# Low parts of split operands: some of the subtractions move from VectorE to GpSimd

### What does this kernel compute?

```python
def sq_relu_mlp(h, w_up, w_down):
    u = jax.nn.relu(h @ w_up)
    return (u * u) @ w_down

x = x + diff_attention(rms_norm(x, attn_norm_g[0]), ...)
x = x + sq_relu_mlp(rms_norm(x, mlp_norm_g[0]), mlp_w_up[0], mlp_w_down[0])
k_sh, v_sh = shared_kv(x, kv_norm_g, w_kv, kv_k_norm_g)
x = x + swa_sink_attention(rms_norm(x, attn_norm_g[1]), ..., k_sh, v_sh)
x = x + sq_relu_mlp(rms_norm(x, mlp_norm_g[1]), mlp_w_up[1], mlp_w_down[1])
```

### Which lines change?

GpSimd makes some of the low parts that VectorE made: refills 1, 3, 5, 11 and 13 of the fourteen of each slice; slots 5 and 6 of units 2 and 3 at the start of each MLP; and pieces t = 3 and 1 of block columns 28, 29 and 30 of the first MLP's result. They are counted by semaphores of their own (`op_split_pool`, `b_split_pool`), and the waits that read the old counts are renumbered. TensorE's first projections wait for one low piece per chunk instead of two. Three semaphores for constants become one.

```diff
+POOL_SLOTS = (5, 6)
+POOL_REFILLS = (1, 3, 5, 11, 13)
+POOL_LOWS = 2 * len(POOL_SLOTS) + SLICES * len(POOL_REFILLS)
+LOWS = SPLITS - POOL_LOWS
...
@@ GpSimd, segment(seg)
+                def unit_lows(slot):
+                    for u in (2, 3):
+                        pool.wait_ge(op_hi, unit_splits(seg, u, slot))
+                        minus(x_part(slot, u, 1), quad[u % 2][:, slot, :], x_part(slot, u, 0).bitcast(F32))\
+                            .then_inc(op_split_pool, 1)
+
+                def refill_lows(s, hs):
+                    for h in hs:
+                        pool.wait_ge(op_hi, refill_splits(seg, s, h))
+                        minus(refill_place(h, 1), refill_place(h, 1).bitcast(F32), refill_place(h, 0).bitcast(F32))\
+                            .then_inc(op_split_pool, 1)
+
+                def last_lows(n):
+                    for t in (3, 1):
+                        i, half, _ = FINAL[t]
+                        c, cols = 2 * (n % 4) + i, slice(HALF * half, HALF * (half + 1))
+                        pool.wait_ge(b_hi_done, 4 * (n % 4) + (0, 3, 2, 1).index(t) + 1)
+                        minus(b_lo[:, c, cols], xT[:, c, cols], b_hi[:, c, cols].bitcast(F32)).then_inc(b_split_pool, 1)
+
                 for n in range(NP):
                     if n:
                         sum_weights(n, 0)
+                    else:
+                        unit_lows(POOL_SLOTS[0])
+                    s, at = divmod(n - NU, 4)
+                    if s >= 0 and at < 2:
+                        refill_lows(s, POOL_REFILLS[3:] if at else POOL_REFILLS[:2])
                     sum_weights(n, 1)
+                    if n == 0:
+                        unit_lows(POOL_SLOTS[1])
+                    if s >= 0 and at == 0:
+                        refill_lows(s, POOL_REFILLS[2:3])
                     if seg == 0 and n > NP - 4:
                         if n == NP - 3:
                             clear()
                         last_squares(n - 1)
                 if seg == 0:
+                    for n in range(NP - 4, NP - 1):
+                        last_lows(n)
                     last_squares(NP - 1)
...
@@ VectorE, segment(seg)
                 def refill_lo(s, h):
+                    if h in POOL_REFILLS:
+                        return
...
-                    if k < 4:
+                    if k < 4 and 3 + k not in POOL_SLOTS:
                         for u in (2, 3):
                             unit_lo(u, 3 + k)
...
                         if k in (218, 220, 222):
-                            for t in (0, 3, 2, 1):
+                            for t in (0, 2):
                                 last_lo(NP - 4 + (k - 218) // 2, t)
...
@@ TensorE
-                        pe.wait_ge(op_split, refill_splits(seg, (n - NU) // 4, 2 * slot + 1))
+                        for h in (2 * slot, 2 * slot + 1):
+                            pe.wait_ge(*refill_low(seg, (n - NU) // 4, h))
...
-                            pe.wait_ge(b_split, 2 * k + 2 if k < KC - 2 else 14)
+                            pe.wait_ge(b_split, k + 1)
```

More of the change, by code:

```diff
@@ L329, in trunk @@
         u_dram = nc.dram_tensor("u_dram", [NU, P, 7, HALF], F32, kind="Internal").ap()
-        const_in, made, made2, made3 = sem("const_in"), sem("made"), sem("made2"), sem("made3")
+        const_in, made = sem("const_in"), sem("made")
         small_mm, sinks_done, lam_exp = sem("small_mm"), sem("sinks_done"), sem("lam_exp")
@@ L357, in trunk @@
         x_parked = [sem(f"x_parked{i}") for i in range(2)]
-        op_hi, op_split = sem("op_hi"), sem("op_split")
+        op_hi, op_split, op_split_pool = sem("op_hi"), sem("op_split"), sem("op_split_pool")
         wq_in = [sem(f"wq_in{i}") for i in range(2)]
@@ L365, in trunk @@
         xT_in = [sem(f"xT_in{i}") for i in range(KC)]
-        y_added, x_kept, b_hi_done, b_split = sem("y_added"), sem("x_kept"), sem("b_hi_done"), sem("b_split")
+        y_added, x_kept, b_hi_done, b_split, b_split_pool = (
+            sem("y_added"), sem("x_kept"), sem("b_hi_done"), sem("b_split"), sem("b_split_pool"))
         ss_sum, r2_diag, r2_made = sem("ss_sum"), sem("r2_diag"), sem("r2_made")
@@ L452, in refill_splits, with unit_low, refill_low @@
             return SPLITS * seg + 28 + 14 * s + h + 1
+        def unit_low(seg, unit, slot):
+            if unit < 2:
+                return op_split, LOWS * seg + 7 * unit + slot + 1
+            if slot in POOL_SLOTS:
+                return op_split_pool, POOL_LOWS * seg + 2 * POOL_SLOTS.index(slot) + unit % 2 + 1
+            return op_split, LOWS * seg + 14 + 2 * slot + unit % 2 + 1
+        def refill_low(seg, s, h):
+            n_pool = len(POOL_REFILLS)
+            earlier = sum(x < h for x in POOL_REFILLS)
+            if h in POOL_REFILLS:
+                return op_split_pool, POOL_LOWS * seg + 2 * len(POOL_SLOTS) + n_pool * s + earlier + 1
+            return op_split, LOWS * seg + 28 - 2 * len(POOL_SLOTS) + (14 - n_pool) * s + h - earlier + 1
         def refill_place(h, part):
@@ L671, in segment @@
                         u = (i + 1) // 2
-                        sp.wait_ge(op_split, unit_splits(seg, u - 2, 6))
+                        sp.wait_ge(*unit_low(seg, u - 2, 6))
                         load_unit(u)
@@ L813, in _ @@
             pool.affine_select(out=ident[:, :], in_=ident[:, :], compare_op=ALU.not_equal, fill=1.0, base=0,
-                               pattern=[[-1, P]], channel_multiplier=1).then_inc(made2, 1)
+                               pattern=[[-1, P]], channel_multiplier=1).then_inc(made, 1)
             def neg_distance(dist, junk, n, base, masks):
@@ L830, in neg_distance @@
                 return last
-            neg_distance(dist_a[:, :], p0[1][:, :], S, S - P, [(slice(0, CH), slice(S - CH, S))]).then_inc(made3, 1)
+            neg_distance(dist_a[:, :], p0[1][:, :], S, S - P, [(slice(0, CH), slice(S - CH, S))]).then_inc(made, 1)
             def norm_steps(out, vec, n):
@@ L1322, in up_read @@
                     if n < 2:
-                        act.wait_ge(op_split, unit_splits(seg, 2 + n, (0, 4, 6, 3)[m]))
+                        act.wait_ge(*unit_low(seg, 2 + n, (0, 4, 6, 3)[m]))
                     elif m == 0:
@@ L1498, in _ @@
             act.wait_ge(x_kept, 16 * 4)
-            act.wait_ge(b_split, 16)
+            act.wait_ge(b_split, 10)
+            act.wait_ge(b_split_pool, 6)
             act.wait_ge(pz, 2)
@@ L1570, in constants @@
                 dve.wait_ge(const_in, 16 * CONSTS)
-                dve.wait_ge(made2, 1)
+                dve.wait_ge(made, 3)
                 nc.vector.tensor_tensor(lam_pr[:, 0:1], lam_in[:, 0:1], lam_in[:, 1:2], ALU.mult)
@@ L1625, in first_head @@
                     dve.wait_ge(x_stored[i], 2 * 16)
-                dve.wait_ge(made3, 1)
+                dve.wait_ge(made, 4)
             def split_panel(panel):
@@ L2143, in transpose_x @@
                 last.then_inc(x_tr, 1)
-            pe.wait_ge(made2, 1)
+            pe.wait_ge(made, 3)
             for n in range(KC):
@@ L2424, in segment @@
                     if n >= NU and n % 4 == 0:
-                        pe.wait_ge(op_split, refill_splits(seg, (n - NU) // 4, 2 * slot + 1))
+                        for h in (2 * slot, 2 * slot + 1):
+                            pe.wait_ge(*refill_low(seg, (n - NU) // 4, h))
                     for kp in range(4):
                         if n == 0:
-                            pe.wait_ge(op_split, unit_splits(seg, kp, slot))
+                            pe.wait_ge(*unit_low(seg, kp, slot))
                         cols = slice(P * kp, P * (kp + 1))
@@ L2457, in project @@
                 if isinstance(job, int) and job == 0 and s == 4:
-                    pe.wait_ge(b_split, 16)
+                    pe.wait_ge(b_split, 10)
+                    pe.wait_ge(b_split_pool, 6)
                 for k in range(KC):
```

### Where does the old version spend its time?

One profiled execution on the slowest core, in us unless ns is written; L12 is line 12 of the kernel. 1 busy time (PEld: TensorE's weight loads), 2 busy tenths in 40 slices (PEclk: granted clock), 3 DMA queues, 4 the chain that ended last, 5 costly groups with the idle time before them and its releaser, 6 DMA issues.

```text
span 2224.9 us, 34714 instructions
## 1 busy us (share of the span) xinstructions
PE 2156.0 (97%) x11580; PEld 1852.0 (83%) x11580; DVE 1551.2 (70%) x2989; ACT 1137.6 (51%) x2427; POOL 768.0 (35%) x1225
## 2 busy tenths in 40 slices
PE   7999999988999999999999999999999999999998
PEld 6999999977878888787888899988788888778787
DVE  6788888886676666867866557675666666886683
ACT  5566666665455555633444356664455555443342
POOL 3333333332632222323335234434622222322321
PEclk9999999999999999999999999989999999999999
DMA  6111110003324444853453111105244445654252
GB/s 209 37 30 30 29 29 22 1 20 122 120 89 152 153 156 157 292 197 116 173 187 112 60 48 37 29 14 167 86 160 151 145 145 212 248 189 157 97 185 73
DMA packets 190917, 257.72 MB, mean 116 GB/s; under 512 B 15136, under 2 KB 139552, under 8 KB 186144
## 3 DMA queue, kind: packets, MB, share of 16 engines
q1 hardware_dynamic: 190752, 255.65, 34.5%
HBM read 174.09 MB, written 79.69 MB: 114 GB/s over the span
## 4 chain that ended last, share of the span: by engine, by line
PE 81%; DVE 8%; issue 5%; ACT 3%; DMA 2%; DVEq 1%; POOLq 1%; POOL 0%; SPq 0%; ACTq 0%
PE score L2123 42%; PE proj L2123 15%; PE trb L2123 14%; PE pv L2123 6%; DVE xop L1516 2%; DVE w_op L1516 1%; PE trb L2166 1%; DMA w_quad<-in_mlp_w_down 1%; ACT p L1088 1%; DMA xop<-u_dram 1%; PE trb L2220 1%; PE trb L2527 1%; DVE p L1703 0%; ACT xop L1010 0%; ACT pb L1462 0%
## 5 line engine op out<-in xcount | busy, mean ns | idle before, releaser
L2123 PE MATMUL score<-xop,w_op 128*128 128x512 f32 x3840 | 891.8, 391 | 12.8 <-DVE xT L1836 5.5
L2123 PEld LDWEIGHTS score<-xop,w_op 128*128 128x128 f32 x3840 | 720.6, 188 | 170.4 <-issue 11.4
L2123 PE MATMUL trb<-xop,w_op 128*128 128x512 f32 x1536 | 366.0, 394 | 9.9 <-DVE quad L1836 3.9
L870 POOL TENSOR_TENSOR w_quad<-w_quad,w_sum 128x512 f32<-128x512 f32 x64 | 88.9, 1389 | 787.6 <-DVE w_op L1516 787.6
L2123 PEld LDWEIGHTS trb<-xop,w_op 128*128 128x128 f32 x1536 | 290.5, 190 | 73.5 <-DVE w_op L1516 8.8
L1010 ACT ACTIVATE w_op<-w_quad 128x512 fp32r<-128x512 f32 (+1 forms) x336 | 215.4, 643 | 244.1 <-PE score L2123 120.2
L1516 DVE TENSOR_TENSOR w_op<-w_quad,w_op 128x512 fp32r<-128x512 f32 (+1 forms) x336 | 292.8, 875 | 41.6 <-ACT w_op L1010 41.6
L1836 DVE TENSOR_TENSOR xT<-score,xT 128x512 f32<-128x512 f32 x160 | 109.9, 687 | 144.0 <-PE score L2123 137.6
L1516 DVE TENSOR_TENSOR xop<-xop 128x1024 fp32r<-128x1024 f32 x112 | 146.5, 1325 | 8.4 <-ACT xop L1010 8.4
L1010 ACT ACTIVATE quad<-score 128x512 f32<-128x512 f32 x96 | 57.3, 597 | 176.6 <-PE score L2123 174.1
L2123 PE MATMUL proj<-wa_hi,a_hi 128*128 128x384 f32 x418 | 142.7, 341 | 0.8 <-DVE v_parts L1517 0.8
(11 more groups left out here) (316 smaller groups left out, 4298.8 us busy)
## 6 DMA issues: line engine op xcount, KB each, us to landing
xop<-u_dram SPq DMA_DIRECT2D x112, 512.0 KB, 5.2
u_dram<-quad SPq DMA_DIRECT2D x32, 1536.0 KB, 9.7
w_quad<-in_mlp_w_up SPq DMA_DIRECT2D x64, 512.0 KB, 5.5
w_quad<-in_mlp_w_down SPq DMA_DIRECT2D x64, 512.0 KB, 4.9
wa_raw<-in_a_w_qkv SPq DMA_DIRECT2D x96, 128.0 KB, 2.5
quad<-xT_dram SPq DMA_DIRECT2D x32, 256.0 KB, 4.0
xT_dram<-xs SPq DMA_DIRECT2D x32, 256.0 KB, 2.4
u_dram<-quad SPq DMA_DIRECT2D x32, 256.0 KB, 3.7
```

The source lines that it names most:

```text
L870: return pool.tensor_tensor(out, x, y, ALU.subtract)
L2123: return nc.tensor.matmul(out, a, b, start=start, stop=stop, **kw)
```

### What were the times without the change?

| | before |
|---|---|
| median of 3 runs | 2222.59 us |
| profiled execution | 2226.64 us |
| its span | 2224.9 us |
| granted TensorE clock, mean | 0.986 |
| TensorE (PE) busy | 2156.0 us (97%) |
| VectorE (DVE) busy | 1551.2 us (70%) |
| ScalarE (ACT) busy | 1137.6 us (51%) |
| GpSimd (POOL) busy | 768.0 us (35%) |

### Did it help?

The kernel now needs 2.3% more time.

The changed kernel takes 2274.34 us (median of 4 runs, 2269.26 to 2280.21) against 2221.82 us for the kernel before in the same comparison: ratio 1.0232, 95% interval 1.0217 to 1.0247. It is 2.3% slower, 52.5 us.

The account below looks back on a forecast made before the run. TensorE was taken to bound the kernel where the change acts, with VectorE making it wait. The terms: 2222.6 + 9 (refills) - 2.5 (end of first MLP) + 0.5 (sum of squares), about 2229 us, range 2212 to 2242.

Parts of the forecast that it names:

- each moved refill: Refill stretches: VectorE loses 1.8 us and saves 1.2 per refill moved to GpSimd, +0.6 us each, 24 us over forty.
- the conversion of VectorE's loss into TensorE's: Refill stretches: VectorE's 21.7 us of idle time takes up more than half of 24 us, leaving 9 us on TensorE.
- The end of the first MLP: Taking six b_lo subtractions from VectorE, behind which an xT addition queued, should give back about 2.5 us of TensorE's wait.
- The start of the MLPs: Slots of units 2 and 3, moved to GpSimd, trade evenly: 1 us either way.
- -2.5 + 0.5: End of the first MLP: 2.5 us given back, of which the later sum of squares costs some 0.5 us.
- The way to the other side: Refill stretches: VectorE's queue up to 6 us shorter each, half of 13.9 us and 2.6 us back, near 2214 us; faster 0.28.

### Why was the prediction wrong?

The forecast was a slowdown of 6 us, to 2229 us (range 2212 to 2242); measured were 52.5 us, to 2274.3 us. That the kernel gets slower, and that it does so because GpSimd and VectorE take turns, was forecast; what the turns cost TensorE was not.

**Main cause.** While GpSimd subtracts one SBUF operand from another, a VectorE instruction that reads two SBUF operands waits for its end. With GpSimd's 40 refill subtractions of 128x1024 in one piece each, VectorE came late to the additions and subtractions that TensorE waits for, and TensorE stood still for up to 3.9 us at a time: 39.6 us in the eight refill stretches, against 13.9 us before. With the refills given back to VectorE alone the kernel took 2231.1 us (43 us less). With the same subtractions on GpSimd cut into four pieces of 128x256 it took 2244.1 us (30 us less), although each refill was then done later. And with 40 subtractions added to the kernel before, in three pieces each, whose results nobody reads, it took 2260.1 us in a single run, against 2227.0 us with memsets in the same places that keep GpSimd busy but read nothing.

The Trainium skill, SBUF — State Buffer, "Who interferes with whom", says that a VectorE instruction with two SBUF inputs contends with a GpSimd instruction that reads SBUF and not with one that only writes it. The pair of runs agrees: 33 us between subtractions and memsets. It also says there that a VectorE instruction with at most one SBUF input, outside the 2-port performance modes, does not contend with GpSimd. The trace agrees: the additions to xT, whose other operand lies in PSUM, took 687 ns on average before and 686 ns after, and 692 ns at the longest.

**Step by step.**

- The forecast said that each moved refill saves VectorE 1.2 us and costs it 1.8 us of waits, 24 us net over forty. That was nearly right. Forty refills at 1.8 us are 72 us; measured, the refill subtractions left on VectorE rose from 1.325 to 1.872 us on average, which is 39 us over 72 of them, and the 128x512 subtractions for the low parts of the weights (w_op, in two groups of rows) rose from 268.9 + 87.7 to 286.9 + 101.4 us, 32 us more: 71 us in all. Net, these groups grew by 19 us (503.1 to 522.5 us).
- The step that failed was the conversion of VectorE's loss into TensorE's: of the 24 us more than half was to vanish in 21.7 us of VectorE idle time, so that 9 us were put on TensorE. TensorE's idle time in the refill stretches grew by 25.7 us (13.9 to 39.6), and the refills as a whole cost 43 us. VectorE's idle time there took up nothing: in windows of the same length it was 30.8 us before and 32.8 us after. It is time in which VectorE waits for TensorE or ScalarE, before or after the stretch in which its queue is full, and a delay inside that stretch is not taken up by it.
- What was not in the sum is the length of one turn. It was priced as total time. One piece or four, GpSimd does the same work, and 30 us lie between them. We read this so: a VectorE queue of instructions of 0.7 to 1.2 us that stands behind one of 2.4 us falls behind at once, and TensorE has only so much work in hand; how much it has was not measured.
- What was not in the sum either is the clock. The granted clock is 0.95 or 0.90 in all eight refill stretches after, which is, as an estimate, (7 x 0.05 + 0.10) x 33 = 14.9 us of full-speed time lost; in four pieces it is 5.0 us, the clock being 1.00 in six of them, and before it was 0.95 in the first stretch of each MLP alone, 3.3 us. In the kernel with one piece, after a wait of 3.90 us, 36 matmuls took 11.28 us; in the one with four, after a wait of 1.55 us, 8.77 us.
- These two, 25.7 us idle and 14.9 - 3.3 = 11.6 us of clock, are 37 of the 43 us that the refills cost. The windows are of one execution of each kernel.
- The end of the first MLP was forecast to give back 2.5 us. It gave nothing: GpSimd's six subtractions ran while VectorE subtracted the low parts of the next projection's weights (wb_lo), four of which took 4.80 us for 2.69, and TensorE's wait there rose from 2.63 to 3.5 us. That they would take the turn from VectorE there was not in the sum.
- The start of the MLPs was called an even trade. With the refills given back, the start of the first took 3.3 us longer than before and that of the second 1.6 us. GpSimd made its unit pieces ahead of a weight sum; ScalarE waited 4.98 us for that sum (1.64 before), and TensorE waited 3.5 us for the copy out of PSUM that stood behind it in ScalarE's queue. This is a cost of GpSimd's own queue and not of turns, and it was not in the sum. With the refills given back, what is left of the change costs 8.6 us (ratio 1.0044, 1.0027 to 1.0061), where the sum had -2.5 + 0.5.
- The way to the other side, up to 8 us faster, supposed that GpSimd's turns fall into free time of VectorE. With GpSimd's 40 refill subtractions left out altogether, that is with free turns, the kernel took 2222.0 us: no faster than before. So even then there was nothing to gain from this change as a whole. Its refill part was worth 9 us.

From the runs, the 52 us come apart as follows: 8.6 us for the rest of the change; -9.1 us for the shorter VectorE queue; 11.6 us for turns in four pieces (measured with GpSimd telling TensorE that it is done before it subtracts, 2233.6 us); 10.5 us where these results are also waited for; 30.2 us for one piece instead of four. What stays open: the 10.5 us hold other differences as well, as the run that nobody waits for reads one operand twice and drains between the pieces. How the 30 us divide between idle time and clock is read off the windows only (14.3 and 9.9 us), and 6 us of them lie outside these. About 6 of the 8.6 us of the rest of the change are found at the start of the MLPs and the end of the first; where the others lie is not shown.

### What carries over to other kernels?

Before moving an elementwise operation with two SBUF inputs from VectorE to GpSimd, look in the trace for places where the two already overlap: if the later one ends its own time after the earlier one's end, the move costs VectorE up to GpSimd's duration. Compare the stall of one turn with what the waiting engine has in hand, not the total with the average idle time, and expect a long TensorE stall (3.90 us here) to be paid again by the clock. Look too at what stands behind the moved work in its new queue: here a weight sum, and behind that ScalarE and TensorE. If the work must be on GpSimd, cut it into pieces about as long as the VectorE instructions beside it; here that alone took 52 us of loss to 21.

### What did the runs show of the hardware?

- The turn goes back and forth one instruction at a time. A 128x256 subtraction on GpSimd took 0.72 us at the least and 1.30 us on average in the run in four pieces (one of 128x1024: 2.40 at the least, 3.01 on average), as each waited for the VectorE instruction before it.
- More GpSimd time can go with less harm: GpSimd was busy 983.7 us with the refill subtractions in four pieces and 903.0 us with one piece each, and the kernel with the former is 30 us faster.
- GpSimd memsets of 128x384, 240 of them at 0.42 us, added to the kernel before, left VectorE's w_op subtractions at 844 ns, the same as without them.
